# Seven block products for eight on two chunk pairs of each gate/up pair

### What is the reference?

```python
D_MODEL, SEQ, D_FF = 2048, 256, 5632

def rms_norm(x, g):
    xf = x.astype(jnp.float32)
    y = xf * lax.rsqrt(jnp.mean(xf * xf, axis=-1, keepdims=True) + EPS)
    return (y * g.astype(jnp.float32)).astype(x.dtype)

def swiglu(u, w1, w3, w2):
    return (jax.nn.silu(u @ w1) * (u @ w3)) @ w2

f = swiglu(rms_norm(h, ffn1_pre_g[i]), ffn1_w1[i], ffn1_w3[i], ffn1_w2[i])
h = h + 0.5 * rms_norm(f, ffn1_post_g[i])
...
f = swiglu(rms_norm(h, ffn2_pre_g[i]), ffn2_w1[i], ffn2_w3[i], ffn2_w2[i])
h = h + 0.5 * rms_norm(f, ffn2_post_g[i])
```

### Which lines change?

In ten of the eleven pairs of each FFN, the weight chunks of gate and up with the same contraction blocks are taken together at two places (chunks 0 and 1, and chunks 7 and 8 of the pair's sixteen). There two token tiles by two contraction blocks, times two contraction blocks by two column blocks (gate, up), are multiplied in seven block products, of three matmuls each, where there were eight. Three of the seven products go straight into banks of `J`, the four others into `A`. VectorE forms four combinations of the weights, both engines split them, and three combinations of the products are added in place into `J` while the ordinary chunks accumulate there. The four combinations of the activations are formed once per FFN. The pair's chunks are loaded and multiplied in a mixed order, the gate ends with chunk 12, and the up slot is left alone while chunk 12 runs. The hidden block is kept unsplit in `H`, and its high and low parts are made in the first column job of down.

In `pair_order` the first two entries are the two columns' chunk 0, then follow gate 2 to 6, the two columns' chunk 1, up 2 to 4, gate 7 and up 5 to 7; `P` is 128, `T` 2, `CK` 2, `SU` 2, `PAIR` 16, `RING` 4, `NP` 11.

```diff
+        H = at("H", 140, [P, DFF // P, S])
+        form_h = at("form_h", 96, [P, 4, NCOL], F32R)
+        form_l = at("form_l", 104, [P, 4, NCOL], F32R)
+        form = at("form", 128, [P, 4, NCOL])
+        xf_h = at("xf_h", 136, [P, SU, 4, P], F32R)
+        xf_l = at("xf_l", 188, [P, SU, 4, P], F32R)
+        xv = at("xv", 128, [P, SU, CK, S])
+        xf = at("xf", 132, [P, SU, 4, P])
+        hid = at("hid", 184, [P, T, NCOL])
...
+        UNIT_AT = (0, 7)
+        def pair_order(f):
+            columns = sorted(("gate", "up"), key=lambda w: slot((w, f, 0)))
+            return ([(w, 0) for w in columns] + [("gate", k) for k in (2, 3, 4, 5, 6)] + [(w, 1) for w in columns]
+                    + [("up", k) for k in (2, 3, 4)] + [("gate", 7)] + [("up", k) for k in (5, 6, 7)])
...
+        UP_HELD = 12
+        GATE_END = 13
+        def pair_chunk(f, o):
+            return first(("gate", f, 0)) + PAIR * (1 + o)
+        def pair_count(f, o, per, n):
+            return per * ((NP - 1) * f + o) + n
...
-                with sp.Fori(1, NP) as j:
-                    chunk[0] = first(("gate", f, 0))
-                    load_job(w1[0], bass.ds(j * NCOL, NCOL), CD, j, 2 * CD)
-                    load_job(w3[0], bass.ds(j * NCOL, NCOL), CD, j, 2 * CD)
+                with sp.Fori(0, (NP - 1) // 2) as i:
+                    for o in range(2):
+                        chunk[0] = pair_chunk(f, o)
+                        col = bass.ds(i * (2 * NCOL) + (1 + o) * NCOL, NCOL)
+                        for which, k in pair_order(f):
+                            load(panel((w1 if which == "gate" else w3)[0], k, col), i, 2 * PAIR, top=(k == 0))
...
+                def product(bank, sh, sl, th, tl, begin, end):
+                    nc.tensor.matmul(bank, sl, th, start=begin, stop=False, skip_group_check=True)
+                    nc.tensor.matmul(bank, sh, th, start=False, stop=False, skip_group_check=True)
+                    return nc.tensor.matmul(bank, sh, tl, start=False, stop=end, skip_group_check=True)
+                def seven_products(u, i, o):
+                    c, per = pair_chunk(f, o) + UNIT_AT[u], 2 * PAIR
+                    r1, r2, k = c % RING, (c + 1) % RING, CK * u
+                    t0, t1 = slice(0, P), slice(P, S)
+                    begin, end = u == 0, u == SU - 1
+                    three = [(A[:, 1, 1], 1, 2), (A[:, 0, 1], 2, 1), (A[:, 1, 0], 0, 0)]
+                    pe.wait_ge(high, lin(c + 1, i, per))
+                    pe.wait_ge(low, lin(c + 1, i, per))
+                    mm = product(A[:, 0, 0], uh[:, k, t0], ul[:, k, t0], wh[:, r1, 0], wl[:, r1, 0], begin, end)
+                    if end:
+                        mm.then_inc(products, 1)
+                    pe.wait_ge(form_high, lin(pair_count(f, o, 2 * SU, 2 * u + 2), i, 4 * SU))
+                    pe.wait_ge(form_low, lin(pair_count(f, o, 2 * SU, 2 * u + 2), i, 4 * SU))
+                    for bank, xs, ws in three:
+                        mm = product(bank, xf_h[:, u, xs], xf_l[:, u, xs], form_h[:, ws], form_l[:, ws], begin, end)
+                        if end:
+                            mm.then_inc(products, 1)
+                    if u == 0:
+                        for which in ("gate", "up"):
+                            s = slot((which, f, 0))
+                            pe.wait_ge(evacuated[s], lin(moved((which, f, 0)) + o, i, 2))
+                    product(J[:, 0, 0], uh[:, k + 1, t0], ul[:, k + 1, t0], wh[:, r1, 1], wl[:, r1, 1], begin, end).then_inc(used, 1)
+                    product(J[:, 0, 1], uh[:, k + 1, t1], ul[:, k + 1, t1], form_h[:, 3], form_l[:, 3], begin, end)
+                    pe.wait_ge(high, lin(c + 2, i, per))
+                    pe.wait_ge(low, lin(c + 2, i, per))
+                    product(J[:, 1, 0], xf_h[:, u, 3], xf_l[:, u, 3], wh[:, r2, 1], wl[:, r2, 1], begin, end).then_inc(used, 1)
+                def formed_pair(i, o):
+                    def plain(which, ks):
+                        def begin(k, t):
+                            return k == SU and t == 1 and column_two(f, which)
+                        token_chunks((which, f, 0), uh, ul, ks, CD - 1, i, 2 * PAIR, over=True, begin=begin)
+                    c = pair_chunk(f, o)
+                    seven_products(0, i, o)
+                    chunk[0] = c + 2
+                    plain("gate", range(2, 7))
+                    seven_products(1, i, o)
+                    chunk[0] = c + UNIT_AT[1] + 2
+                    plain("up", range(2, 5))
+                    pe.wait_ge(seeded, lin(pair_count(f, o, 5, 4), i, 10))
+                    plain("gate", range(7, 8))
+                    pe.wait_ge(seeded, lin(pair_count(f, o, 5, 5), i, 10))
+                    plain("up", range(5, 8))
+                def split_wait(k):
+                    if k < (NP - 1) * M // CK:
+                        pe.wait_ge(down_high, f * (NP - 1) * M // CK + k + 1)
+                        pe.wait_ge(down_low, f * (NP - 1) * M // CK + k + 1)
...
+                def silu(gates):
                     for t in range(T):
-                        a = nc.scalar.activation(silu_g[:, t], tok(slot(("gate", f, 0)))[:, t], ACT.Silu, scale=sr_u[:, t:t + 1])
-                    a.then_inc(evacuated[slot(("gate", f, 0))], 1)
-
-                def hidden_high(i):
-                    act.wait_ge(hid_loaded, lin(16 * 16 * (turned_before(f) + 1), i, 16 * 16))
+                        a = nc.scalar.activation(hid[:, t], gates[:, t], ACT.Silu, scale=sr_u[:, t:t + 1])
+                    a.then_inc(evacuated[slot(gate)], 1)
+                def keep_hidden(i, o):
+                    act.wait_ge(hid_loaded, lin(256 * pair_count(f, o, 1, 1), i, 512))
                     for t in range(T):
-                        a = nc.scalar.activation(in_blocks(hidh[:, bass.ds(i * M, M), t * P:(t + 1) * P]), hraw_blocks(t), ACT.Copy)
-                    a.then_inc(hid_high, 1)
+                        a = nc.scalar.activation(in_blocks(H[:, bass.ds(i * (2 * M) + o * M, M), t * P:(t + 1) * P]), hraw_blocks(t), ACT.Copy)
+                    a.then_inc(hid_kept, 1)
...
+                def down_split(n):
+                    act.wait_ge(hid_kept, kept_count(f, n * CK // M + 1))
+                    nc.scalar.activation(hidh[:, n * CK:(n + 1) * CK], H[:, n * CK:(n + 1) * CK], ACT.Copy).then_inc(down_high, 1)
...
+                def form_split(u, h, i, o):
+                    act.wait_ge(formed, lin(pair_count(f, o, 3 * SU, 3 * u + (1, 3)[h]), i, 6 * SU))
+                    nc.scalar.activation(form_h[:, 2 * h:2 * h + 2], form[:, 2 * h:2 * h + 2], ACT.Copy).then_inc(form_high, 1)
+                def formed_unit(u, i, o, between=lambda: None):
+                    c, per = pair_chunk(f, o) + UNIT_AT[u], 2 * PAIR
+                    form_split(u, 0, i, o)
+                    split(c, i, per)
+                    between()
+                    form_split(u, 1, i, o)
+                    split(c + 1, i, per, slice(1, CK))
+                def formed_pair(i, o):
+                    c, per = pair_chunk(f, o), 2 * PAIR
+                    def last_silu():
+                        act.wait_ge(used, lin(c - PAIR + GATE_END, i, per))
+                        silu(tok(slot(gate)))
+                    formed_unit(0, i, o, last_silu)
+                    for n in range(2, UNIT_AT[1]):
+                        split(c + n, i, per)
+                    formed_unit(1, i, o)
+                    act.wait_ge(form_low, lin(pair_count(f, o, 2 * SU, 2 * SU), i, 4 * SU))
+                    act.wait_ge(products, lin(pair_count(f, o, 4, 1), i, 8))
+                    nc.scalar.activation(form[:, 0], A[:, 0, 0], ACT.Copy).then_inc(product_kept, 1)
+                    keep_hidden(i, o)
+                    for n in range(UNIT_AT[1] + 2, PAIR):
+                        split(c + n, i, per)
...
+                def gate_product(ups):
                     for t in range(T):
-                        h, l = (in_blocks(x[:, bass.ds(i * M, M), t * P:(t + 1) * P]) for x in (hidh, hidl))
-                        o = nc.vector.tensor_tensor(l, hraw_blocks(t), h.bitcast(F32), ALU.subtract)
-                    o.then_inc(hid_low, 1)
+                        h = nc.vector.scalar_tensor_tensor(out=hid[:, t], in0=ups[:, t], scalar=sr_u[:, t:t + 1],
+                                                           in1=hid[:, t], op0=ALU.mult, op1=ALU.mult)
+                    h.then_inc(evacuated[slot(up)], 1)
...
+                def weight_forms(u, i, o):
+                    c, per = pair_chunk(f, o) + UNIT_AT[u], 2 * PAIR
+                    r1, r2 = c % RING, (c + 1) % RING
+                    for n, r in ((0, r1), (1, r2)):
+                        dve.wait_ge(loaded[r], lin(16 * ((c + n) // RING + 1), i, 16 * per // RING))
+                    def step_of(ins, n):
+                        ins.then_inc(formed, 1)
```

(168 more changed lines are left out.)

100 lines of the change are left out of this document (48 added, 52 removed).

### Where does the old version spend its time?

How to read it: one execution, slowest core, us unless ns; L and a number is a source line. 1 busy time by engine, 2 the same in 40 slices (tenths; PEclk the granted TensorE clock), 3 DMA queues, 4 the chain that set the end, 5 groups by cost and what they waited for, 6 DMA issues and landing times.

```text
span 2696.0 us, 35440 instructions
## 1 busy us (share of the span) xinstructions
PE 2686.7 (100%) x12324; PEld 2237.9 (83%) x12324; DVE 1625.4 (60%) x1899; ACT 1301.4 (48%) x1484; POOL 433.7 (16%) x771
## 2 busy tenths in 40 slices
PE   9999999999999999999999999999999999999998
PEld 8888888888888888888888888888888888888887
DVE  5555555544577555878888865566565555554444
ACT  5444444444455444455565653455654444444443
POOL 1121212000011100132332301232101212120000
PEclk9999999999999999999999999999999999999999
DMA  7676767666676776777677676777557767676664
GB/s 246 203 210 199 208 201 209 197 198 198 175 199 205 214 218 189 201 205 230 201 214 226 198 208 203 209 237 218 177 182 208 207 202 209 202 209 197 198 196 159
DMA packets 324265, 550.24 MB, mean 204 GB/s; under 512 B 62576, under 2 KB 63472, under 8 KB 323920
## 3 DMA queue, kind: packets, MB, share of 16 engines
q1 hardware_dynamic: 263520, 504.00, 62.4%
q0 software_dynamic: 27840, 41.06, 5.6%
q10 hardware_dynamic: 32816, 4.01, 1.0%
HBM read 519.53 MB, written 2.16 MB: 194 GB/s over the span
## 4 chain that ended last, share of the span: by engine, by line
PE 99%; DVE 1%; ACT 0%; ACTq 0%; issue 0%; DVEq 0%
PE J L716 31%; PE J L717 30%; PE J L722 30%; PE J L797 1%; PE J L754 1%; PE J L757 1%; PE J L756 1%; PE A L1026 1%; PE A L1025 1%; PE J L769 0%; PE A L811 0%; PE J L734 0%; PE J L736 0%; PE J L735 0%; PE A L831 0%; PE A L1036 0%
## 5 line engine op out<-in xcount | busy, mean ns | idle before, releaser
L1655 DVE TENSOR_TENSOR wl<-raw,wh 128x1024 fp32r<-128x1024 f32 x950 | 1155.3, 1222 | 935.3 <-ACT wh L1178 927.3
L1178 ACT ACTIVATE wh<-raw 128x1024 fp32r<-128x1024 f32 x950 | 1002.5, 1060 | 1225.9 <-PE J L722 1120.3
L716 PE MATMUL J<-wh,ul 128*128 128x512 f32 x2512 | 979.9, 390 | 0.0
L717 PE MATMUL J<-wh,uh 128*128 128x512 f32 x2512 | 977.5, 389 | 0.0
L722 PE MATMUL J<-wl,uh 128*128 128x512 f32 x2512 | 671.5, 389 | 0.0
L722 PEld LDWEIGHTS J<-wl,uh 128*128 128x128 f32 x2512 | 471.5, 188 | 98.1
L716 PEld LDWEIGHTS J<-wh,ul 128*128 128x128 f32 x2512 | 471.7, 188 | 97.5
L717 PEld LDWEIGHTS J<-wh,uh 128*128 128x128 f32 x2512 | 471.5, 188 | 97.0
L576 POOL DMA_DIRECT2D hraw<-turned x320 | 173.2, 550 | 734.4 <-DVE turned L1842 727.9
L716 PE MATMUL J<-wh,hidl 128*128 128x512 f32 x680 | 264.7, 389 | 0.0
L717 PE MATMUL J<-wh,hidh 128*128 128x512 f32 x680 | 264.5, 389 | 0.0
(11 more groups left out here) (303 smaller groups left out, 1918.9 us busy)
## 6 DMA issues: line engine op xcount, KB each, us to landing
raw<-in_ffn_w_dram SPq DMA_DIRECT2D x528, 512.0 KB, 4.4
raw<-in_w_in_dram SPq DMA_DIRECT2D x257, 512.0 KB, 4.2
raw<-in_w_ssd_out_dram SPq DMA_DIRECT2D x64, 512.0 KB, 4.2
raw<-in_w_pool_out_dram SPq DMA_DIRECT2D x32, 512.0 KB, 4.2
raw<-in_w_mix_out_dram SPq DMA_DIRECT2D x32, 512.0 KB, 5.9
hraw<-turned POOLq DMA_DIRECT2D x320, 32.0 KB, 4.0
csb<-cs_dram POOLq DMA_DIRECT2D x16, 512.0 KB, 7.5
raw<-in_pool_w_dram SPq DMA_DIRECT2D x8, 512.0 KB, 4.6
```

Of the source, the lines that this page charges most:

```text
L716: nc.tensor.matmul(o[:, t], b, wh[:, r, kk], start=(k == 0 and kk == 0), stop=False)
L717: nc.tensor.matmul(o[:, t], a, wh[:, r, kk], start=False, stop=False)
L1178: nc.scalar.activation(wh[:, r], raw[:, r], ACT.Copy).then_inc(high, 1)
L1655: nc.vector.tensor_tensor(wl[:, r], raw[:, r], wh[:, r].bitcast(F32), ALU.subtract).then_inc(low, 1)
```

### What were the times without the change?

| what | before |
|---|---|
| time, median of 3 runs | 2698.5 us (2697.72 to 2699.82) |
| span of the profiled execution | 2696.0 us |
| PE busy | 2686.7 us (100%), 12324 matmuls |
| VectorE (DVE) busy | 1625.4 us (60%) |
| ScalarE (ACT) busy | 1301.4 us (48%) |
| HBM read | 519.53 MB |
| chain that ended last | PE 99%, DVE 1% |

### What happened to the run time?

New time over old: 1.0085, so slower.

The kernel after takes 2721.48 us (median of 4, 2719.85 to 2722.28), the kernel before 2698.13 us beside it. The ratio is 1.0085 with a 95% interval of 1.0071 to 1.0099: 23 us slower, where 2691 us was forecast.

The account below looks back on a forecast made before the run. TensorE was taken to bound the kernel: 27.2 us saved would give 2671.3 us, but 1.1 of 1.36 us per pair return as waits, leaving about 7 us of gain: 2691 us, range 2671 to 2715.

Parts of the forecast that it names:

- TensorE bounds the kernel before: In the window of the gate/up pairs TensorE is busy 42.00 of 42.00 us, VectorE 22.16, ScalarE 19.00.
- a matmul's price of 0.227 us: One TensorE product takes 0.227 us; removing 120 in twenty pairs saves 27.2 us, all on the path.
- the new work fits on VectorE as a sum: Forms, low parts, sums and PSUM additions raise VectorE from about 23 to about 35 of 43 us per pair.
- The first deadline: Unit two's sums before the last up chunks: VectorE needs 15.9 to 16.1 us, TensorE arrives after 15.6; stall about 0.4.
- The second deadline: Next pair's first J product waits for VectorE's gating product; TensorE arrives about 0.7 us before it ends.
- two deadlines decide: Sums and gating product alone cause waits: 1.1 of the 1.36 us saved per pair return.
- The strongest way to the other side: Each semaphore step in both deadlines' chains costs 0.1 us more; stalls about 2 us per pair, about 2712 us; slower overall 0.28.
- the two chains: The work leading to unit two's sums, 15.9 to 16.1 us, and that leading to the next pair's gating product.

### Why was the prediction wrong?

The main cause of the 23 us: in the formed pairs a serial chain through ScalarE, VectorE and a load of weights takes longer to go round than TensorE's shortened work. It sets the period of a pair, from gating product to gating product, where TensorE alone would need 42.16 us (43.52 less six matmuls of 0.227): 43.3 to 45.2 us, and 47.6 and 47.7 us in one pair of each FFN, where ScalarE waited 2.3 us for the DMA that brings the hidden block. Moving one copy of that block (1.14 us, on ScalarE) behind two splits of chunks, with nothing else changed, took the copy and the late DMA out of the chain and brought the kernel from 2721.5 to 2696.3 us. Taking out ScalarE's load of its function table brought it to 2705.7, putting the gating product ahead of 1.8 us of splits on VectorE also to 2705.7, both of these to 2689.1, and all three edits to 2677.3 us. The load of weights, 4.9 us in the chain, is its longest link outside TensorE and was changed in no run.

- That TensorE bounds the kernel before, and a matmul's price of 0.227 us: right. With the three edits the gating products of most pairs stand 42.1 to 42.9 us apart, and the best version (the three edits and the SiLU behind the form split) takes 2675.2 us, where the sum without any wait gave 2671.3.
- That the new work fits on VectorE as a sum: right. VectorE is as busy at 2689 us as at 2721 us (1882 us), and with the three edits and 120 matmuls added again the kernel takes 2699.5 us, the time of before, with all of the new work in it.
- The first deadline, the sums of the second unit ahead of the last up chunks (0.4 us a pair): too long. The prediction let VectorE end 15.9 to 16.1 us after the second unit starts and TensorE arrive after 15.6. In one pair the unit starts at 165.38 us and VectorE's second addition ends at 180.50, 15.13 us later, and so it does in 17 of the 20 pairs (15.5 us in one, 17.5 in the two with the late DMA). TensorE waited there once in the whole span, for 0.5 us, in a pair with the late DMA. What the sum left out is what comes behind: the same unbroken work of VectorE decides when the next chunk is loaded, and so when the next pair's forms begin.
- The second deadline, the gating product (0.7 us a pair): right in size, 13.2 us in 19 places. Setting the product earlier removed this wait and 15.8 us. The sum of the two is added up wrongly, though: 0.25 us of gain in each of twenty pairs are 5 us, not the 7 that the forecast uses.
- The step that failed is "two deadlines decide", each met or missed inside its own pair, with 1.1 us a pair (22 us) coming back as waits. About 46 us came back. There was a third deadline, put at nothing: the low parts of the forms at the second product of the first unit, 18.0 us in 15 places, 1.4 to 2.0 us in the first pair of each turn of the loop. And the three hang together in one chain from pair to pair, so that the copy of the hidden block, which the prediction counted in the first deadline only, cost 25.2 us, through waits at the other two. The third deadline has a chain of its own, forms, their high and low parts, which passes ScalarE's Silu and a table load of 1.28 us ahead of it; neither stands in the prediction. The profile before could have warned of it only indirectly: its loop had no such load, because its first pair took its SiLU ahead of the loop; the change moved that SiLU into the loop. With one Silu of a 128x1 tile before the loop the wait fell to 1.8 us. With the SiLU and its load behind the form split and the gating product early, the kernel took 2688.3 us, as it did with that product early and the loads removed (2689.1): a load in that place costs nothing.
- The load's length could have been read beforehand. The Trainium skill, "ScalarE: Activation LUTs", section "What ACT_TABLE_LOAD costs", gives about 1283 ns for the load and another 1380 ns for a drain. The load agrees with this trace, 1283 ns in each row; a drain of that length does not show, since the split ahead of the load ends at 141.62 us, the load runs from 141.64 and the Silu starts at 142.93.
- Two more terms were left out. The forms want two chunks of `raw`, and VectorE waits for the second (53.1 us over 40 units, VectorE's idle time, not TensorE's). In the kernel after the load behind this wait is a link of the chain, 5% of what ended last. No run removed it; with the three edits the wait is even longer (61.1 us), yet the chain has only 1% in this load. And each interruption costs TensorE about 0.25 us beyond its row.
- The strongest way to the other side, stalls of about 2 us per pair and 2712 us, came near in size, by luck: the waits and restarts come to 2.2 us a pair. Its reason, steps that are each 0.1 us dearer in the two chains, does not hold: the first chain was shorter than counted, 15.13 us for 15.9 to 16.1.

The sum over the kernel after: 27.2 us saved; 34.3 us of waits, 9.7 us of restarts, 1.7 us of a lower clock (below), together 45.7 us lost. That makes 18.5 of the 21.9 us between the spans; the remaining 3.4 us have no row and stay open.

### What carries over to other kernels?

Where work on a bounding engine is replaced by sums on engines that have slack, draw the whole ring back to that engine over one period, loads of the next data included, and put only what the ring needs into it: copies for later use, and function calls that may bring a table load, go behind. The name on a wait tells its last link, not its cause: the copy whose place cost 25 us appeared in waits for other things. When a transformation loses, look at what stands ahead of the late operation in program order before giving it up; here three small edits turned 23 us of loss into 21 us of gain.

### What did the runs show of the hardware?

A pause of 1.96 us in TensorE's work was followed by a stretch at the lower clock. In the kernel after the window of 410 to 420 us has a granted clock of 0.83:

```profile
410.00:420.00 10.00, 8.04 (x27) 5.64 (x27) 8.34 (x10) 6.27 (x9) 0.00 (x0) 0.83 0.50 150
```

```profile
416.22 0.61 PE L958 MATMUL A<-form_l,xf_h 128*128 128x512 f32 x1
416.63 0.63 PE L956 MATMUL A<-form_h,xf_l 128*128 128x512 f32 x1
417.06 0.63 PE L957 MATMUL A<-form_h,xf_h 128*128 128x512 f32 x1
```

There most matmuls start 0.43 us apart instead of 0.23, which is the level of 1.2 GHz instead of 2.4; the seven steps from 416.22 to 419.46 us take 3.24 us where 1.59 is usual, 1.7 us lost. Other pauses of the same length in the same profile (1.95 us before 58.30, 1.96 us before 2384.11) were followed by no such stretch, so the pause alone does not decide; what else does was not tried. Five of the other profiles have one such stretch each, after pauses of 1.96 to 2.44 us, while a pause of 2.77 us (before 384.14, in the kernel with the gating product early) was followed by none.

A pause costs TensorE more than itself: in the stream of 128x512 matmuls, 0.227 us apart, each of the waits in the formed pairs took 0.23 to 0.29 us beyond the idle time that its row shows.

Additions into PSUM by VectorE, in place in `J`, took 1.226 us for 1024 columns, about as long as its splits between SBUF tiles (1.221), while TensorE accumulated into other banks.
